# A two-layer hybrid decoder on eight cores: where the second layer's first two weight units land, how the opening takes its square roots, and how the result leaves

## The chip, the cores and the metric

The kernel runs as one program on the 8 cores of a Trainium2 chip. Each core computes 64 of the 512 output rows, and for that each of them computes the whole first layer. The metric is the device time of one execution on the slowest core, in microseconds (us). The engines are TensorE (PE, with its weight loads PEld), VectorE (DVE), ScalarE (ACT), GpSimd (POOL) and SyncE (SP), which issues the transfers.

## The reference, cut to what matters

```python
def rmsnorm(x, g):
    return x * lax.rsqrt(jnp.mean(x * x, axis=-1, keepdims=True) + RMS_EPS) * g

# layer A: gated linear attention, 4 heads, chunks of 64
proj = h @ w_in                        # q, k, v, z, lr
log_a = jax.nn.log_sigmoid(lr @ w_gate_up + b_gate) / 16
b = jnp.cumsum(gi, axis=2)             # running sums of the log gates
o = (causal attention of q, k, v with decay exp(b_t - b_s))
o = rmsnorm(o, g_out) * jax.nn.silu(z);  x = x + o @ w_out

# layer B: three groups of dilated window attention over keys and values
# projected once from rmsnorm(x, kv_norm), merged by their log sums
kv = (rmsnorm(x, kv_norm) @ w_kv)
o = (sum over groups) * jax.nn.silu(z);  x = x + o @ w_out
return rmsnorm(x, final_norm)
```

SEQ is 512, D_MODEL 1024, all in float32. x is (1, 512, 1024).

## The kernel before, in words

**Arithmetic.** Accurate products are made of three passes (`product`, L1475): each operand is split into a rounded part (`hi`, ScalarE, L636) and a remainder (`lo`, VectorE, L952).

**Opening (up to the first head).** x comes in four blocks of 128 rows, which TensorE transposes into `hT` (two tensors of 128 x 8 x 512, the rounded rows and their remainders; 2 MB each). ScalarE takes the sums of squares (`squares`). VectorE makes the four roots per partition with an integer start value and three Newton steps (`root_steps`, 12 small instructions, L981). It then makes the gate inputs from the logits and the roots (L1042), ScalarE takes exp and ln of them (L699 to L701), VectorE finishes the log gates (L1052). Meanwhile TensorE makes the first head's q and k (`features_out`). It spreads the roots over all partitions by a product of ones with four diagonals (L1048, L1570), which VectorE copies out (L1055), and sums the log gates along the rows by a product with a triangle (L1576), once all four blocks are there. ScalarE copies the sums to `bT` (L705). The first value unit of head 0 is split (L702, L1222) before the head begins.

**First layer.** Four heads (`head`), each with value, gate and output units of 1 MB that go through two raw slots. `hT` is read last by the gate (z) product of the last head; the output products after it read other tensors. PSUM has four banks for projections (`PJ`) and four for attention (`AT`); each has a written plan of who empties it (`PJ_PRO`, `AT_PRO`, ...), from which the numbers to wait for are counted.

**Second layer.** Its weights are 44 units of 2 MB. `USED` is the order in which TensorE reads them: first the query units `U_Q0` (four, products q0p0 and q0p1), then `U_Q1`, the absorbed key units `U_WK`, and so on. A unit has a place (`PLACE`), of which there are 11: 0 to 2 in `arena`, 3 to 5 in `wstore`, 6 and 7 in `arena_f`, 8 (`BIG`) in `big`, 9 and 10 (`H_HI`, `H_LO`) in the memory of `hT`. SyncE issues the loads in the order `LOADS`, each behind a wait for the last reader of its place (`load_big`, L534; L570 to L588). The first three are issued within the last head once the attention tables are done, the fourth a little later. Six places turn as a ring; 6 and 7 are used once, early; 8, 9 and 10 once, at the end. SyncE works strictly in order, so a load behind a wait holds back all that follow. Between two of these loads it issues eight small transfers that gather this core's rows (`OWN_ROWS_AHEAD_OF`, L581).

After the first layer, the rows of `x1` are normalised and turned into `hT` again (`transposed`, L661, by ScalarE; `transposed_lo`, L989, by VectorE), while TensorE runs the first query product. The class products (`class_by_parts`, L1821) read weights that ScalarE casts (`class_weights_hi`, L839) and VectorE takes the remainder of (L1303).

**Tail.** Two output column halves are added to `x_own` (L1434), squares are summed over both (L938, L1959), a root is taken, and SyncE sends the result as two transfers (L595).

Of the kernel before, what the change touches and what calls it, by code (L numbers as in the profile page):

```python
# [64 lines left out]
PJ_PRO, AT_PRO = ["D", None] * 2, ["D"] * 14 + ["A"] * 4  # L65
# [20 lines left out]
PRO = adds(PJ_PRO, AT_PRO, [1, 1], dv=RSQ + 1)  # L86
# [67 lines left out]
EARLY = {0: 0, 1: 1, 2: 2, 3: 6, 4: 3, 5: 4, 6: 5, 7: 7}  # L154
# [3 lines left out]
def places():  # L158

    place = {USED[n]: p for n, p in EARLY.items()}  # L160
    free = [EARLY[n] for n in range(len(EARLY)) if EARLY[n] not in (6, 7)]
    for u in USED[len(EARLY):]:
        if u == U_V1 + 3:
            free.remove(5)
        if u in LATE:
            place[u] = LATE[u]
            continue
        place[u] = free.pop(0)
        free.append(place[u])
    return place  # L170
# [3 lines left out]
OWN_ROWS_AHEAD_OF = next(u for u in LOADS[4:] if any(PLACE[w] == PLACE[u] for w in LOADS[:LOADS.index(u)]))  # L174
# [115 lines left out]
def trunk(nc, x, front_in, w_gate_up, gate_bias_in, w_qk, w_first, w_second, final_norm, masks, core_consts, out):  # L290
    ctx = ExitStack()
    with ctx:
# [141 lines left out]
        dv = sem("dv")  # L434
        dp, dph, dpl = sem("dp"), sem("dph"), sem("dpl")
# [90 lines left out]
        def _(sp):  # L526
# [43 lines left out]
            for u in LOADS[4:]:  # L570
                if not units_before(u):
                    if PLACE[u] == BIG:
                        sp.wait_ge(t_full, T_USES.nth("pt7"))
                    elif PLACE[u] in (H_HI, H_LO):
                        sp.wait_ge(t_full, T_USES.nth("ph33"))
# [18 lines left out]
            for half in range(2):  # L594
                sp.dma_start(out[:, 512 * half:512 * (half + 1)], x_own[half * OWN:(half + 1) * OWN, :]).then_inc(out_done, 16)  # L595
# [3 lines left out]
        def _(pool):  # L599
            pool.memset(ones, 1.0).then_inc(ones_set, 1)  # L600
            pool.wait_ge(ones_set, 1)
            pool.tensor_copy(ones_r, ones).then_inc(ones_set, 1)

# [31 lines left out]
        def _(act):  # L635
            def hi(c, k, unit):  # L636
# [7 lines left out]
                for m in range(2):  # L644
# [51 lines left out]
            hi(c, 1, FIRST_QK[1])  # L696
            for b in range(NB):
# [3 lines left out]
                nc.scalar.activation(gate[:, b, :], gate[:, b, :], ACT.Ln, bias=1.0).then_inc(u_ln, 1)  # L701
            hi(c, 2, v_a(0, 0))  # L702
# [240 lines left out]
            nc.scalar.activation(rstd[:, 0:1], nwt[:, 1:2], ACT.Exp, scale=-0.5).then_inc(root_log, 1)  # L943

        @block.vector
        def _(dve):
# [89 lines left out]
            root_steps(c, 0, DM)  # L1036
            nc.vector.tensor_copy(r_x, rstd)
            nc.vector.tensor_scalar(r_x_half, rstd, 0.5, None, ALU.mult)
            lo(c, 1, FIRST_QK[1])
            for b in range(NB):  # L1040
# [6 lines left out]
            for b in range(NB):  # L1047
                ins = nc.vector.tensor_scalar(root_diag[:, b, :], ident, rstd[:, b:b + 1], None, ALU.mult)  # L1048
            ins.then_inc(dv, 1)
            for b in range(NB):  # L1050
# [3 lines left out]
            dve.wait_ge(at_full, KC + 6)  # L1054
            nc.vector.tensor_copy(root_row, AT[1][:, :]).then_inc(at_fd, 1)  # L1055
            dve.wait_ge(at_fd, KC + 6)
# [192 lines left out]
            nc.vector.tensor_copy(r_row[:, :], o[:, 0:P]).then_inc(g_fd, 1)  # L1249
            transposed_lo(c, 0, KC, 4)  # L1250
# [184 lines left out]
            dve.wait_ge(ss_done, 2)  # L1435
            dve.wait_ge(fn_in, 32)
            nc.vector.scalar_tensor_tensor(out=x_own[:, :], in0=x_own[:, :], scalar=-1.0, in1=fnorm, op0=ALU.mult,
# [11 lines left out]
            nc.vector.tensor_scalar(x_own[:, :], x_own[:, :], r, None, ALU.mult).then_inc(y_done, 1)  # L1449

        @block.tensor
        def _(pe):
# [113 lines left out]
            pe.wait_ge(dv, c("dv", RSQ + 1))  # L1566
# [5 lines left out]
            pe.wait_ge(lg_done, NB)  # L1572
            for h in range(GH):
                o = att(c, AT_PRO, KC + 6 + h)
                for b in range(NB):
                    ins = nc.tensor.matmul(o[:, b * P:(b + 1) * P], lgate[:, b, h * P:(h + 1) * P], tri,  # L1576
# [457 lines left out]
```

## Time and profile before

| | us |
|---|---|
| median of 3 runs | 666.61 (665.62 to 753.06) |
| the profiled execution | 663.49 |
| its span on the slowest core (core 0) | 661.6 |
| spans of cores 0 to 7 | 661.6, 656.9, 656.1, 660.3, 661.3, 657.2, 661.3, 655.9 |
| TensorE busy, core 0 | 641.2 (97%) |
| VectorE, ScalarE, GpSimd busy | 377.7, 245.2, 72.9 |
| moved by DMA | 127.29 MB, 192 GB/s over the span |

Busy time is the time in which an engine has an instruction at work. A matmul's end is modelled, so a busy TensorE is not TensorE at its peak, and at half the clock it counts as busy too: the granted clock has to be read beside it. Line numbers (L1478) are those of the kernel before; "PE PJ L1478" is TensorE writing bank PJ at that line. In a wait "A <- B", A waited for B. Times in the views count from the start of the core's span.

### The profile page before, as it was taken

The page shows a single profiled execution, that of the slowest core. Times are in us where ns is not written, and L with a number is a line of the kernel's source. Part 1 is how long each engine was busy: PE and PEld are TensorE (multiplying, and loading weights), DVE is VectorE, ACT ScalarE, POOL GpSimd, SP SyncE. Part 2 cuts the span into 40 slices and gives each one's busy share as a digit, 9 for nine tenths or more (in the row PEclk, how much of TensorE's full clock was granted, in tenths as well). Part 3 has the DMA queues.
Part 4 walks back from the last instruction along what each step waited for, and adds up shares of the span by engine and source line. Part 5 has one row for each costly group of instructions (what it writes and reads, how often), then busy time and mean ns, then how long its engine had stood idle before and what let it go on. Part 6 is the DMA issues. An engine that isn't in the chain of part 4 may idle for free.

```text
span 661.6 us, 10838 instructions; the slowest of 8 cores (655.9 to 661.6 us)
## 1 busy us (share of the span) xinstructions
PE 641.2 (97%) x4500; PEld 500.6 (76%) x4500; DVE 377.7 (57%) x839; ACT 245.2 (37%) x454; POOL 72.9 (11%) x80
## 2 busy tenths in 40 slices
PE   4999999999999999999999999999998999999996
PEld 4778888888888888888888876668675855559784
DVE  4886567668276866478654766362716647823111
ACT  5666254235262442453424415120314533623000
POOL 0033000150000430003300001051600000000000
PEclk9999999999999999999999999999997999999998
DMA  7412015210133121041329666999999999999780
GB/s 220 170 64 96 33 64 208 95 69 33 33 127 128 63 97 33 18 174 65 124 97 306 236 254 209 333 340 346 342 338 345 343 346 340 339 333 357 262 301 17
DMA packets 12833, 127.29 MB, mean 192 GB/s; under 512 B 1552, under 2 KB 1680, under 8 KB 4080
## 3 DMA queue, kind: packets, MB, share of 16 engines
q1 hardware_dynamic: 12784, 126.59, 56.3%
q8 instruction: 36, 0.59, 0.3%
q14 instruction: 13, 0.11, 0.0%
HBM read 126.06 MB, written 0.26 MB: 191 GB/s over the span
## 4 chain that ended last, share of the span: by engine, by line
PE 81%; DMA 9%; DVE 6%; POOL 2%; ACT 1%; issue 1%; SPq 0%; DVEq 0%
PE PJ L1478 49%; PE AT L1478 9%; DMA arena<-in_w_second 8%; PE PJ L1727 5%; PE AT L1599 3%; PE PJ L1710 2%; PE PJ L1942 2%; PE PJ L1930 2%; POOL x L631 2%; PE PJ L1792 1%; DMA x<-in_x 1%; PE PJ L1739 1%; PE AT L1620 1%; DVE arena_w L1309 1%; DVE big L1354 1%; PE AT L1576 1%
## 5 line engine op out<-in xcount | busy, mean ns | idle before, releaser
L1478 PE MATMUL PJ<-wstore_r,hT_hi 128*128 128x512 f32 x512 | 159.8, 393 | 0.0
L1478 PEld LDWEIGHTS PJ<-wstore_r,hT_hi 128*128 128x128 f32 x512 | 94.6, 188 | 19.0
L646 ACT ACTIVATE wstore_r<-wstore,front 128x128 fp32r<-128x128 f32 (+2 forms) x144 | 78.0, 619 | 65.9 <-PE PJ L1478 65.9
L1478 PE MATMUL PJ<-wstore_r,hT_lo 128*128 128x512 f32 x256 | 99.9, 390 | 0.0
L1478 PE MATMUL PJ<-wstore_r,arena_r 128*128 128x512 f32 x400 | 96.6, 395 | 0.0
L961 DVE SCALAR_TENSOR_TENSOR wstore_r<-wstore,front,wstore_r 128x128 fp32r<-128x128 f32 (+2 forms) x144 | 86.5, 661 | 12.8 <-ACT wstore_r L646 12.7
L1478 PEld LDWEIGHTS PJ<-wstore_r,arena_r 128*128 128x128 f32 x400 | 75.1, 188 | 17.7 <-DVE x L1074 0.2
L612 POOL TENSOR_TENSOR arena<-arena 128x256 f32<-128x256 f32 x28 | 26.6, 951 | 275.9 <-ACT arena L739 229.8
L1074 DVE TENSOR_TENSOR x<-PJ,x 128x512 f32<-128x512 f32 x64 | 42.8, 687 | 23.7 <-PE PJ L1478 23.5
L1478 PEld LDWEIGHTS PJ<-wstore_r,hT_lo 128*128 128x128 f32 x256 | 48.0, 188 | 10.3
L1478 PE MATMUL PJ<-hT_hi,wstore_r 128*128 128x512 f32 x128 | 41.0, 392 | 0.0
L1108 DVE TENSOR_TENSOR arena<-arena 128x256 f32<-128x256 f32 x56 | 23.1, 456 | 10.7 <-PE AT L1599 8.5
L1478 PE MATMUL AT<-arena_r 128*128 128x512 f32 x120 | 27.9, 389 | 0.0
L1478 PEld LDWEIGHTS PJ<-hT_hi,wstore_r 128*128 128x128 f32 x128 | 24.0, 188 | 5.0
L827 ACT ACTIVATE arena_r<-x 128x512 fp32r<-128x512 f32 x16 | 10.1, 632 | 46.9 <-POOL x L631 46.9
L734 ACT ACTIVATE arena<-arena 128x512 f32<-128x512 f32 x28 | 17.6, 627 | 26.6 <-POOL arena L613 26.6
L1599 PEld LDWEIGHTS AT<-arena 128*64 128x64 f32 (+6 forms) x224 | 24.4, 176 | 2.8 <-issue 1.4
L1478 PEld LDWEIGHTS AT<-arena_r 128*128 128x128 f32 x120 | 22.5, 188 | 4.7
L1128 DVE COPY_PREDICATED arena<-cst,AT 64x64 f32<-64x64 int32 (+6 forms) x112 | 18.1, 246 | 13.8 <-issue 13.5
L631 POOL TENSOR_TENSOR x<-x,front 128x512 f32<-128x512 f32 x16 | 21.5, 1376 | 38.9 <-DVE x L1275 38.9
L970 DVE TENSOR_SCALAR small<-small 128x4 f32<-128x4 f32 x6 | 1.0, 169 | 43.3 <-ACT scr L769 42.9
L1478 PE MATMUL PJ<-hT_lo,wstore_r 128*128 128x512 f32 x64 | 24.9, 389 | 0.0
(249 smaller groups left out, 1024.9 us busy)
## 6 DMA issues: line engine op xcount, KB each, us to landing
arena<-in_w_second SPq DMA_DIRECT2D x21, 2048.0 KB, 20.9
wstore<-in_w_second SPq DMA_DIRECT2D x18, 2048.0 KB, 22.2
wstore<-in_w_first SPq DMA_DIRECT2D x24, 1024.0 KB, 4.8
wstore<-in_w_qk SPq DMA_DIRECT2D x8, 512.0 KB, 3.5
arena_f<-in_w_second SPq DMA_DIRECT2D x2, 2048.0 KB, 18.7
hT_store<-in_w_second SPq DMA_DIRECT2D x2, 2048.0 KB, 13.1
x<-in_x SPq DMA_DIRECT2D x4, 512.0 KB, 7.6
big<-in_w_second SPq DMA_DIRECT2D x1, 2048.0 KB, 21.3
```

The lines of the kernel that those rows point to most:

```text
L612: pool.tensor_tensor(d[:, :, 0, :], ref, v[:, :, 0, :], ALU.subtract)
L631: pool.tensor_tensor(absorbed_raw(h), absorbed_raw(h), gain[:, G_KV:G_KV + KC].unsqueeze(2).to_broadcast([P, KC, OWN]), ALU.mult).then_inc ...
L646: ins = nc.scalar.activation(dst[:, j, :], src[:, j, :], ACT.Copy, scale=gain[:, unit[3] + j:unit[3] + j + 1])
L734: nc.scalar.activation(ee[:, i % 2, :], ee[:, i % 2, :], ACT.Exp).then_inc(lve, 1)
L961: ins = nc.vector.scalar_tensor_tensor(out=dst[:, j, :], in0=src[:, j, :], scalar=gain[:, unit[3] + j:unit[3] + j + 1], in1=h[:, j, :], op ...
L1074: nc.vector.tensor_tensor(o, PJ[(tile + t) % 4][:, :], o, ALU.add).then_inc(pj_fd, 1)
L1108: ins = nc.vector.tensor_tensor(d, s, e, ALU.mult)
L1128: ins = nc.vector.copy_predicated(atd[s, b, :].rearrange("p (n u l) -> p n u l", u=2, l=L)[:, :, 1, :], m[s].rearrange("p (n u l) -> p n u ...
L1478: ins = nc.tensor.matmul(out_ap, stat_[a], mov[b], start=start and i == 0, stop=stop and i == 2)
L1599: ins = nc.tensor.matmul(o[s, b * 64:b * 64 + 64].rearrange("p (n l) -> p n l", l=LEVELS[i]), d[:, s], q, start=True, stop=True)
L1710: ins = nc.tensor.matmul(o[half_rows(half), :], lhs[:, k, 0:OWN], w[:, k % KHALF, 512 * half:512 * (half + 1)], start=k == 0, stop=k == KC ...
L1727: ins = nc.tensor.matmul(o[QUAD * q:QUAD * (q + 1), 256 * s:256 * (s + 1)], lhs[:, k, QUAD * s:QUAD * (s + 1)], w[:, k % KHALF, cols], sta ...
```

## The change

Five edits are made together.

1. Units 0 and 1 of `USED` (both of `U_Q0`) get the places 9 and 10, in the memory of `hT`, and are the fifth and sixth loads; they wait for the last head's z product. The others move up by two places, and two more units are loaded before the ring is used again. The gather of own rows moves to the third load that reuses a place. VectorE's copy of the second set of rows waits for the product that reads unit 1.
2. The roots of the opening: VectorE makes the variance, ScalarE ln and exp(-0.5 ln), VectorE one Newton step. ScalarE's and VectorE's work on the second q/k unit is split in halves around it.
3. The four diagonals become one product on GpSimd; the copy of the spread roots goes from VectorE to ScalarE.
4. Gate inputs and log gates are interleaved, and the sums of heads 0 to 2 are run block by block as the log gates come; head 3 follows.
5. The tail: the product with the final gain is written to `stage` and no longer waits for the squares; ScalarE issues the second half of the result.

```diff
@@ -62,7 +62,7 @@
...
-PJ_PRO, AT_PRO = ["D", None] * 2, ["D"] * 14 + ["A"] * 4
+PJ_PRO, AT_PRO = ["D", None] * 2, ["D"] * 13 + ["A"] * 5
 PJ_HEAD, AT_HEAD = ["D"] * 8 + ["D", None] * 2 + ["D"] * 16, ["D"] * 18 + [None] * 2
@@ -83,7 +83,7 @@
...
 PER_HEAD = dict(dp=1, dph=1, dpl=1, dv=RSQ + 3, lvd=NL, lve=NL + 1, lvq=NL, bh=1, at_hi=2, ats=1, qd=1, sq=4, vh=4, th=4, oth=4)
-PRO = adds(PJ_PRO, AT_PRO, [1, 1], dv=RSQ + 1)
+PRO = adds(PJ_PRO, AT_PRO, [1, 1], dv=4)
@@ -151,14 +151,14 @@
...
 LATE = {U_V0 + 3: BIG, U_OUT: H_HI, U_OUT + 1: H_LO}
-EARLY = {0: 0, 1: 1, 2: 2, 3: 6, 4: 3, 5: 4, 6: 5, 7: 7}
+EARLY = {2: 0, 3: 1, 4: 2, 5: 6, 0: H_HI, 1: H_LO, 6: 3, 8: 4, 9: 5, 7: 7}
 LOADS = [USED[n] for n in EARLY] + USED[len(EARLY):]
...
     place = {USED[n]: p for n, p in EARLY.items()}
-    free = [EARLY[n] for n in range(len(EARLY)) if EARLY[n] not in (6, 7)]
+    free = [EARLY[n] for n in range(len(EARLY)) if EARLY[n] < 6]
     for u in USED[len(EARLY):]:
@@ -171,7 +171,7 @@
...
 PLACE = places()
-OWN_ROWS_AHEAD_OF = next(u for u in LOADS[4:] if any(PLACE[w] == PLACE[u] for w in LOADS[:LOADS.index(u)]))
+OWN_ROWS_AHEAD_OF = [u for u in LOADS[4:] if any(PLACE[w] == PLACE[u] for w in LOADS[:LOADS.index(u)])][2]
@@ -432,6 +432,7 @@
...
         dv = sem("dv")
+        root_seed, diag_set = sem("root_seed"), sem("diag_set")
         dp, dph, dpl = sem("dp"), sem("dph"), sem("dpl")
@@ -568,11 +569,11 @@
...
             for u in LOADS[4:]:
-                if not units_before(u):
-                    if PLACE[u] == BIG:
-                        sp.wait_ge(t_full, T_USES.nth("pt7"))
-                    elif PLACE[u] in (H_HI, H_LO):
-                        sp.wait_ge(t_full, T_USES.nth("ph33"))
+                if u in LATE:
+                    sp.wait_ge(t_full, T_USES.nth("pt7" if PLACE[u] == BIG else "ph33"))
+                elif not units_before(u):
+                    if PLACE[u] in (H_HI, H_LO):
+                        sp.wait_ge(pj_full, c("pj_full", LAST["ends"][3]))
                     elif PLACE[u] == 3:
@@ -591,8 +592,7 @@
...
             sp.wait_ge(y_done, 1)
-            for half in range(2):
-                sp.dma_start(out[:, 512 * half:512 * (half + 1)], x_own[half * OWN:(half + 1) * OWN, :]).then_inc(out_done, 16)
+            sp.dma_start(out[:, 0:512], x_own[0:OWN, :]).then_inc(out_done, 16)
             sp.wait_ge(out_done, 32)
@@ -600,6 +600,10 @@
...
             pool.tensor_copy(ones_r, ones).then_inc(ones_set, 1)
+            pool.wait_ge(front_landed, 16)
+            pool.wait_ge(dv, 4)
+            pool.tensor_tensor(root_diag[:, :, :], ident.unsqueeze(1).to_broadcast([P, NB, P]),
+                               rstd.unsqueeze(2).to_broadcast([P, NB, P]), ALU.mult).then_inc(diag_set, 1)
@@ -633,7 +637,7 @@
...
         def _(act):
-            def hi(c, k, unit):
+            def hi(c, k, unit, halves=(0, 1)):
@@ -641,7 +645,7 @@
...
                 half = unit[1] // 2
-                for m in range(2):
+                for m in halves:
                     for j in range(m * half, (m + 1) * half):
@@ -693,12 +697,19 @@
...
             squares((3,), 0)
-            hi(c, 1, FIRST_QK[1])
+            hi(c, 1, FIRST_QK[1], (0,))
+            act.wait_ge(dv, 1)
+            nc.scalar.activation(nwt, var, ACT.Ln).then_inc(root_seed, 1)
+            act.wait_ge(root_seed, 1)
+            nc.scalar.activation(rstd, nwt, ACT.Exp, scale=-0.5).then_inc(root_seed, 1)
+            hi(c, 1, FIRST_QK[1], (1,))
             for b in range(NB):
...
                 nc.scalar.activation(gate[:, b, :], gate[:, b, :], ACT.Ln, bias=1.0).then_inc(u_ln, 1)
+            act.wait_ge(at_full, KC + 6)
+            nc.scalar.activation(root_row, AT[1][:, :], ACT.Copy).then_inc(at_fa, 1)
             hi(c, 2, v_a(0, 0))
@@ -941,6 +952,8 @@
...
             nc.scalar.activation(rstd[:, 0:1], nwt[:, 1:2], ACT.Exp, scale=-0.5).then_inc(root_log, 1)
+            act.wait_ge(y_done, 1)
+            act.dma_start(out[:, 512:1024], x_own[OWN:2 * OWN, :]).then_inc(out_done, 16)
@@ -1033,27 +1046,37 @@
...
             dve.wait_ge(sq_done, NB)
-            root_steps(c, 0, DM)
-            nc.vector.tensor_copy(r_x, rstd)
-            nc.vector.tensor_scalar(r_x_half, rstd, 0.5, None, ALU.mult)
-            lo(c, 1, FIRST_QK[1])
-            for b in range(NB):
+            link(c, 0, root_step(0, ss, var, rstd, nwt, DM))
+            lo(c, 1, FIRST_QK[1], (0,))
+            dve.wait_ge(root_seed, 2)
+            link(c, 1, nc.vector.tensor_tensor(nwt, rstd, rstd, ALU.mult))
+            link(c, 2, nc.vector.scalar_tensor_tensor(out=nwt, in0=nwt, scalar=-0.5, in1=var, op0=ALU.mult, op1=ALU.mult))
+            link(c, 3, nc.vector.scalar_tensor_tensor(out=rstd, in0=nwt, scalar=1.5, in1=rstd, op0=ALU.add, op1=ALU.mult))
+
+            def gate_input(b):
                 dve.wait_ge(at_full, KC + 2 + b)
...
                                         ALU.bitwise_and).then_inc(u_abs, 1)
-            for b in range(NB):
-                ins = nc.vector.tensor_scalar(root_diag[:, b, :], ident, rstd[:, b:b + 1], None, ALU.mult)
-            ins.then_inc(dv, 1)
-            for b in range(NB):
+
+            def log_gate(b):
                 dve.wait_ge(u_ln, b + 1)
...
                                                in1=gate[:, b, :], op0=ALU.min, op1=ALU.subtract).then_inc(lg_done, 1)
-            dve.wait_ge(at_full, KC + 6)
-            nc.vector.tensor_copy(root_row, AT[1][:, :]).then_inc(at_fd, 1)
-            dve.wait_ge(at_fd, KC + 6)
+
+            gate_input(0)
+            gate_input(1)
+            lo(c, 1, FIRST_QK[1], (1,))
+            gate_input(2)
+            log_gate(0)
+            gate_input(3)
+            for b in range(1, NB):
+                log_gate(b)
+            nc.vector.tensor_copy(r_x, rstd)
+            nc.vector.tensor_scalar(r_x_half, rstd, 0.5, None, ALU.mult)
+            dve.wait_ge(at_fa, 1)
@@ -1247,6 +1270,7 @@
...
             nc.vector.tensor_copy(r_row[:, :], o[:, 0:P]).then_inc(g_fd, 1)
+            dve.wait_ge(g_full, G_USES.nth("q0p0"))
             transposed_lo(c, 0, KC, 4)
@@ -1432,9 +1456,10 @@
...
                 nc.vector.tensor_tensor(x_own[:, w], PJ[G_USES.at(name) % 4][:, 0:256], x_own[:, w], ALU.add).then_inc(x2_done, 1)
-            dve.wait_ge(ss_done, 2)
+            dve.wait_ge(x2_done, 2)
             dve.wait_ge(fn_in, 32)
-            nc.vector.scalar_tensor_tensor(out=x_own[:, :], in0=x_own[:, :], scalar=-1.0, in1=fnorm, op0=ALU.mult,
+            dve.wait_ge(t_full, T_USES.nth("ot1"))
+            nc.vector.scalar_tensor_tensor(out=stage[:, 0, :], in0=x_own[:, :], scalar=-1.0, in1=fnorm, op0=ALU.mult,
                                            op1=ALU.mult).then_inc(xf_done, 1)
@@ -1446,7 +1471,7 @@
...
             dve.wait_ge(xf_done, 1)
-            nc.vector.tensor_scalar(x_own[:, :], x_own[:, :], r, None, ALU.mult).then_inc(y_done, 1)
+            nc.vector.tensor_scalar(x_own[:, :], stage[:, 0, :], r, None, ALU.mult).then_inc(y_done, 1)
@@ -1563,19 +1588,23 @@
...
             features_out(c, PJ_PRO, 1, FIRST_QK[1], 2)
-            pe.wait_ge(dv, c("dv", RSQ + 1))
+            pe.wait_ge(diag_set, 1)
             pe.wait_ge(ones_set, 1)
...
             ins.then_inc(at_full, 1)
-            pe.wait_ge(lg_done, NB)
-            for h in range(GH):
-                o = att(c, AT_PRO, KC + 6 + h)
-                for b in range(NB):
-                    ins = nc.tensor.matmul(o[:, b * P:(b + 1) * P], lgate[:, b, h * P:(h + 1) * P], tri,
-                                           start=True, stop=True)
-                ins.then_inc(at_full, 1)
+            sums = [att(c, AT_PRO, KC + 6 + h) for h in range(GH - 1)]
+            for b in range(NB):
+                pe.wait_ge(lg_done, b + 1)
+                for h, o in enumerate(sums):
+                    ins = nc.tensor.matmul(o[:, b * P:(b + 1) * P], lgate[:, b, h * P:(h + 1) * P], tri, start=True, stop=True)
+                    if b == NB - 1:
+                        ins.then_inc(at_full, 1)
+            o = att(c, AT_PRO, KC + 9)
+            for b in range(NB):
+                ins = nc.tensor.matmul(o[:, b * P:(b + 1) * P], lgate[:, b, 3 * P:4 * P], tri, start=True, stop=True)
+            ins.then_inc(at_full, 1)
```

## Rows read from the trace of the kernel before

**Rows 1.** A line of the page: its head

```profile
span 661.6 us, 10838 instructions; the slowest of 8 cores (655.9 to 661.6 us)
```

**Rows 2.** Waits of TensorE, core 0, whole span (us in total, times, longest us)

```profile
PE PJ L1478 <- DVE arena_w L1309: 3.2, 1, 3.2
PE AT L1576 <- DVE big L1052: 1.2, 1, 1.2
PE PJ L1478 <- DVE wstore_r L1309: 0.8, 1, 0.8
```

**Rows 3.** Waits of TensorE, core 4, whole span

```profile
PE PJ L1478 <- DVE arena_w L1309: 4.2, 2, 2.5
```

**Rows 4.** Chain of waits, core 0, second layer (start us, us, what)

```profile
472.29 27.75 DMA arena<-in_w_second
500.06 1.92 ACT hT_hi L853
502.00 2.30 DVE arena_w L1309
...
548.33 1.92 ACT arena_r L853
```

**Rows 5.** Stretches of core 0: us, engines' busy us, then granted clock, DMA share, GB/s

```profile
376.00:382.00 6.00, 6.00 (x27) 4.87 (x26) 4.89 (x6) 3.16 (x4) 0.00 (x0) 1.00 0.00 0
440.00:500.00 60.00, 59.80 (x872) 44.54 (x868) 25.90 (x36) 11.73 (x18) 19.49 (x15) 1.00 1.00 341
504.40:510.40 6.00, 5.96 (x14) 4.71 (x15) 5.47 (x5) 3.71 (x2) 0.00 (x0) 0.51 1.00 339
```

**Rows 6.** The same view of core 5

```profile
530.00:560.00 30.00, 28.07 (x124) 15.98 (x121) 19.30 (x43) 8.49 (x13) 0.00 (x0) 0.89 1.00 347
```

**Rows 7.** Timeline of TensorE, core 5 (start us, us, what, idle before)

```profile
546.63 0.77 PE L1478 MATMUL PJ<-arena_r 128*128 128x512 f32 x1 [1.93 <-DVE arena_w L1309]
```

**Rows 8.** Timeline of SyncE's issues, core 0 (start us, us over all issues)

```profile
382.29 18.06 SPq L541 DMA_DIRECT2D wstore<-in_w_second  x3
...
402.67 5.28 SPq L586 DMA_DIRECT2D x_own<-arena_f  x8
```

**Rows 9.** Timeline of TensorE, core 0, at the readers that free places

```profile
364.46 7.14 PE L1478 MATMUL PJ<-wstore_r,arena_r 128*128 128x512 f32 x30
...
403.45 5.39 PE L1727 MATMUL PJ<-arena,arena_f 128*32 128x256 f32 x96
...
418.84 3.64 PE L1727 MATMUL PJ<-arena_f,own_cst 128*32 128x256 f32 x64
...
541.14 2.00 PE L1842 MATMUL AT<-x,arena_f 128*128 128x64 f32 x16
```

**Rows 10.** Timeline of ScalarE, core 0, before the class casts

```profile
487.41 1.06 ACT L837 ACTIVATE arena_r<-arena_f 128x1024 fp32r<-128x1024 f32 x1 [2.09 <-PE AT L1478]
```

**Rows 11.** Timeline of all engines, core 0, opening

```profile
32.24 2.49 DVE L1052 SCALAR_TENSOR_TENSOR big<-big 128x512 f32<-128x512 f32 x4
...
34.78 3.84 PE L1576 MATMUL AT<-front,big 128*128 128x128 f32 x32 [1.25 <-DVE big L1052]
```

**Rows 12.** Timeline of VectorE, core 0, first head

```profile
45.26 3.51 DVE L961 SCALAR_TENSOR_TENSOR wstore_r<-wstore,front,wstore_r 128x512 fp32r<-128x512 f32 x4
...
56.07 2.81 DVE L961 SCALAR_TENSOR_TENSOR wstore_r<-wstore,front,wstore_r 128x512 fp32r<-128x512 f32 x4 [1.92 <-ACT wstore_r L646]
```

**Rows 13.** Timeline of GpSimd, core 0

```profile
410.33 1.28 POOL L619 TENSOR_TENSOR own_cst<-arena_f,r_row 128x512 f32<-128x512 f32 x1 [86.05 <-DVE r_row L1249]
```

**Rows 14.** Timeline of all engines, core 0, tail

```profile
655.95 0.69 DVE L1437 SCALAR_TENSOR_TENSOR x_own<-x_own,own_cst 128x512 f32<-128x512 f32 x1 [0.57 <-ACT scr L938]
655.97 0.38 PE L1959 MATMUL AT<-small,own_cst 128*128 128x1 f32 x2 [0.75 <-ACT scr L938]
...
656.75 0.20 ACT L941 ACTIVATE small<-small 128x1 f32<-128x1 f32 x1 [0.83 <-DVE small L1441]
...
658.26 1.17 SPq L595 DMA_DIRECT2D out_y<-x_own  x2
```

## The prediction

> **What bounds the kernel now.** I began with the cores [rows 1]: core 0 ends last at 661.6 us, the first at 655.9. The waits of TensorE [rows 2] say why. From 40 us to the tail it is out of work for more than 0.3 us at two places alone on core 0, both in the second layer's class products: 3.2 us for VectorE's remainders at 504 us, 0.8 us at 569. Ahead of that stand the load of x, the opening's transposes and 1.2 us for the log gates. So busy time bounds the kernel, and what can be won are stalls, the half clock behind them, and the tail. I then followed the 3.2 us back in the chain of waits [rows 4]: VectorE from 502.00, ScalarE from 500.06, and before that a transfer issued at 472.29 that landed 27.75 us later. One 2 MB unit (2.097 MB) at the 341 GB/s of the stretch 440 to 500 us [rows 5] takes 6.15 us, so some four others stood ahead of it: a backlog. The stretch behind the stall [rows 5] has a granted clock of 0.51 for 6 us (the 1.2 GHz level), though TensorE is busy in it. The SyncE queue [rows 8] and the stretches of the DMA [rows 5] show where the backlog could be cut: from 376 to 382 us nothing is moved, because no place is free, and from 412 us on the engines are never empty.
>
> **Part 1, two units into the first layer's rows.** It takes nothing out of the transfers; it lets two start earlier. They wait for the last head's z product, which ends at 364.46 [rows 9]. SyncE issues nothing from 361 us to 382.29 [rows 8], so their two issues delay nothing. The early four units are under way until about 375 (zero from 376, [rows 5]); then 2 x 6.15 puts the new ones at about 387. Their reader, the first query product, starts at 403.45 [rows 9]: 16 us of room. Places 3, 4, 5 and 7 are filled at 382.29, 388.8 and 400.4 as before, with two later units among them. The ring's next issue, which was at 408.00, now waits for the unit read until 418.84 [rows 9]. At 400 us two units are still to be moved, until about 414, so the DMA idles some 5 us of the 12.3 that it was ahead. The eight row transfers (5.28 us of SyncE, [rows 8]) now stand ahead of one unit that could start at 425.8 and starts at 427.6; it is needed in the absorptions after 461 us, so that is hidden.
> From the ring's reuse on, the places come free by the same reads. The unit of the stall is issued at 472.29 in both orders, now behind about two units instead of four: the eight units issued from 418.84 to 450 and the two at 465 and 469, at 6.15 each, end by my count at about 469 and 481, so it lands at about 488, between 485 (nothing ahead) and 494 (half of the lead lost). ScalarE is free at 488.5 [rows 10], its cast and VectorE's take 1.92 + 2.30 [rows 4], and TensorE, which started at 504.44 after 3.17 us of waiting, comes free at 501.27. Even at 494 the product starts in time. Gain: 3.17 us of stall, and 6 us at 0.51 of the clock are another 2.9 us [rows 5]. What is late next: the casts of the value units. In the chain the one at 548.33 waited for its transfer [rows 4]; its other condition, the score product of the row at 541.14, is done at 543.1 [rows 9]. With TensorE 6.1 us earlier it could start at 537. I have its transfer landing at about 536, so the room is small, but VectorE then has the remainders at 543.4 and TensorE asks for them at about 546. The 0.8 us at 569 goes too, since VectorE's run from 550 starts with that cast. Sum 6.9 us on core 0. Core 5 has no stall at 504, but 1.9 us at 546.6 and a clock of 0.89 over 530 to 560 [rows 6, 7], which is worth 1.9 + 3.3 = 5.2 us: the same cause one unit later.
> VectorE's rows copy now waits for the end of the first query product, 413.35 in TensorE's timeline, instead of 411.09. Its four instructions of 0.62 each then end at 415.9, and TensorE's second group of transposes, which reuses their banks from 415.19 every 0.48 us, needs the last at 416.6: no stall, with 0.7 us of room. If not, at most 2.3 us.
>
> **Part 2, the opening.** Before, VectorE does 12 steps of 0.2 us from 22.21, then remainders, gate inputs, four diagonals (0.87) and only then the four log gates, 32.24 to 34.73; TensorE idles 1.25 us until 34.78 and then needs 3.84 for the sums [rows 11]. After, I step it through: variance to 22.4; ScalarE's half (1.2), Ln and Exp (0.2 each, as in the tail, [rows 14]) to 23.8; half of the remainders to 24.4; three steps to 25.0; two gate inputs at 1.12 to 27.3; the other half of the remainders to 28.4, wanted by TensorE at 29.6; then input, log, input to 31.3 and the last three logs to 33.3. TensorE has its broadcast from 32.38 to 33.54 and runs the 16 sums without a gap to 37.38 instead of 38.62: 1.24 us. The four VectorE diagonals become one GpSimd product. Its nearest row is 1.28 us for 128x512 [rows 13], so it is done at 26.4, under TensorE's work; without that cover it costs its 1.3 us. Against the gain: ScalarE now copies the root row (0.6) and begins the first value unit at 34.2 instead of 32.97. Its first half is at VectorE by 35.5, remainders by 37.0, against TensorE at 37.38: 0.4 us of room. The first level's factors, now ready at about 42.75, come 0.4 us earlier, while TensorE wants them at 42.9 instead of 44.1. Bounds: nothing, if one of these slips, to 1.25. I take 1.2.
> VectorE beside GpSimd is slower in one row: 3.51 us for four remainders, where four cost 2.81 alone [rows 12]. That bound, 0.7 us, would eat the room and cut the gain to 0.9. The Trainium skill, "SBUF — State Buffer", section "Who interferes with whom", says that VectorE is kept out by GpSimd's reads only where it has two inputs in SBUF; by it the gate input under the GpSimd product, with one operand in PSUM, loses nothing. I keep 1.2 with 0.9 in the range.
>
> **Part 3, the tail.** The scaled product (0.69) no longer waits for the second sum of squares: it starts after VectorE's own 655.39 instead of 655.95, so the 1/n step starts when the small matmul is done, 656.35, instead of 656.65 [rows 14]: 0.3 us. The second half of the result goes out on ScalarE's queue. SyncE's two issues take 1.17 us [rows 14], so the second starts 0.58 earlier if ScalarE's issue costs what one of SyncE's does. No row shows an issue of ScalarE. At 1.17 it wins nothing, at three times SyncE's 0.58 it loses 0.6. Taken: 0.55, from -0.6 to 0.6; its work is the same kind as SyncE's, and the landing stays.
>
> **Sum.** Core 0: 6.9 + 1.2 + 0.85 = 8.9, so 661.6 becomes 652.7; core 5 becomes 657.2 - 5.2 - 2.0 = 650.0; cores 3, 4 and 6 (660.3 to 661.3; core 4 alone waited 4.2 us, [rows 3]) come between. So core 0 stays the last. The profiled execution was 663.49, 1.9 us over its span: 654.6 after. The median of the runs, 666.61, is 3.1 us above the profiled one; taken off there, 8.9 give 657.7. I forecast **657.7 us**, 1.3% less.
>
> **Rivals.**
> 1. The supply stall stays, whole or half: the DMA idles longer around 414 to 419 or moves less than 341 GB/s in scattered issues. For: from 400.4 to 418.84 no new unit is issued, and the queue runs dry in it. Against: ScalarE idle for 11.6 us before 500.06, of which only 3.2 + 4.2 are needed. Then only 2 us of parts 2 and 3 and up to half of part 1 are left: 661 to 664.6. Chance 0.13.
> 2. The timed executions lose more to supply than the profiled one, which is 3.1 us faster than their median; then the change takes that too: 651 to 655. For: the cores differ by 5.7 us by such stalls. Chance 0.12, of which a third lies beyond 2%.
> 3. The opening gains nothing and its new tightness gives a small stall with a half-clock stretch: 1.2 + 3 back, 660 to 662. Against: 1.25 us of idleness at 33.5 left the clock at 1.00. Chance 0.06.
> 4. Slower: the two units start too late. Their issue stands ahead of all others in SyncE's queue; if it passes not at 364.5 but only when the products after it end, at 400, then six units start there, the first lands after 406 and the second at 412, and TensorE stops at 403.45 for 9 us; at half clock for 6 us that is 12 us, the 504 stall returns (6.9 not gained), and 666.6 + 12 - 2 = 677. It decides once the second unit lands later than 403.45 + 8 or so. Against: nothing after 364.46 reads those rows. Chance 0.04; with whatever else is worse 0.05.
>
>
> **Chances.** Forecast 0.64, its own range 655.5 to 660.5. Range over the cases: 654 to 663.5. Over 2% (13.3 us, about what a measurement of this kernel tells from no change) faster: a third of rival 2, 0.04 to 0.05. Slower by over 2% (above 679.9): the far end of rival 4, 0.02. Within: 0.93.
>
> **What would show it.** DMA at work in 376 to 387 us, idle near 414 to 418; two landings before 390; the first class cast at 488 to 490 and no TensorE wait near 501, clock 1.00 in that stretch; the cast of the first value unit no longer released by a transfer; sums ending at 37.4; result issues side by side. It is wrong if TensorE waits at 403, if the 504 stall stays, or if a new wait stands at 29, 37, 43 or 415 us.

## The result, and the profile after

The changed kernel takes **0.9881 of the time of the kernel before, 95% interval 0.9846 to 0.9916**; of 666.12 us, the median of before in this comparison, that is 658.2 us, against the 657.7 forecast. Its profiled execution took 657.22 us with a span of 655.4 (before 663.49 and 661.6, [rows 1]). A second comparison gave 0.9857 (0.983 to 0.9884). The ratios are used, not the raw median of the changed kernel (685.55 us), because in three of the four executions behind that median two cores of one die ran at a lower granted clock and took longer, up to 692.4 us.

The first view is the spans and clocks of the cores, after:

```profile
core 0: 650.7 us, clock 0.997
core 1: 654.4 us, clock 0.996
core 2: 655.3 us, clock 0.994
core 3: 651.0 us, clock 0.998
core 4: 655.1 us, clock 0.995
core 5: 650.6 us, clock 0.999
core 6: 655.4 us, clock 0.997
core 7: 649.5 us, clock 0.998
```

Core 0 went from 661.6 to 650.7 and is no longer last; 1.8 us of that is a better start and not the change (see below). The cores now stand in two groups, 649.5 to 651.0 and 654.4 to 655.4. The mean over the cores fell from 658.8 to 652.8, by 6.1 us, and the slowest by 6.2. The next view, ScalarE's casts of core 0 and, behind the "...", of core 2, has start, duration and, in brackets, the idle time and its releaser:

```profile
487.25 3.72 ACT L864 ACTIVATE hT_hi<-wstore 128x2048 fp32r<-128x2048 f32 x2 [2.25 <-DMA wstore<-in_w_second]
...
537.70 3.71 ACT L864 ACTIVATE arena_r<-arena 128x2048 fp32r<-128x2048 f32 x2 [5.17 <-DMA arena<-in_w_second]
...
490.29 3.72 ACT L864 ACTIVATE hT_hi<-wstore 128x2048 fp32r<-128x2048 f32 x2 [5.00 <-DMA wstore<-in_w_second]
...
540.66 3.71 ACT L864 ACTIVATE arena_r<-arena 128x2048 fp32r<-128x2048 f32 x2 [7.83 <-DMA arena<-in_w_second]
```

The first class cast of core 0 starts at 487.25 instead of 500.06 [rows 4]: the 3.2 us wait of TensorE at 504 us is gone, and so are the shorter ones of the other cores there. The cast of the first value unit starts at 537.70 instead of 548.33 and is still released by a transfer. On core 2 it comes at 540.66, and TensorE waits. These are TensorE's first value products, of core 0 and then of core 2, and some stretches of core 2 (columns: us, busy PE, PEld, DVE, ACT, POOL, granted clock, DMA share, GB/s):

```profile
543.27 0.50 PE L1503 MATMUL PJ<-arena_r 128*128 128x512 f32 x1
...
545.04 0.76 PE L1503 MATMUL PJ<-arena_r 128*128 128x512 f32 x1 [1.41 <-DVE arena_w L1333]
```

```profile
412.00:420.00 8.00, 8.00 (x136) 5.42 (x136) 5.32 (x11) 2.06 (x4) 0.00 (x0) 1.00 0.32 111
440.00:500.00 60.00, 59.80 (x844) 44.75 (x834) 29.12 (x37) 17.15 (x20) 16.32 (x12) 1.00 1.00 341
490.00:530.00 40.00, 40.00 (x336) 28.71 (x330) 24.33 (x19) 21.79 (x18) 0.00 (x0) 1.00 1.00 343
545.00:555.00 10.00, 9.96 (x28) 7.40 (x29) 9.64 (x27) 2.05 (x6) 0.00 (x0) 0.69 1.01 340
530.00:570.00 40.00, 38.59 (x163) 22.77 (x159) 28.69 (x67) 15.44 (x23) 0.00 (x0) 0.91 1.00 341
```

Core 0 asks at 543.27 and finds its operand; core 2 would have asked at 543.63 and gets it at 545.04. Behind that wait part of the 10 us runs at the 1.2 GHz level (mean clock 0.69; 0.91 over 40 us is 3.6 us lost). Cores 1, 4 and 6 wait 1.22, 0.86 and 0.55 us at the same place, cores 1 and 6 another 0.80 and 0.77 at 562 to 563; the other four wait for nothing there. Each wait is short, but they fall on the four last cores.

The lead of the transfers is read from one stretch, the 130 us from the issue of the two units to the class casts. Core 0 before, then core 0 after:

```profile
360.00:490.00 130.00, 129.44 (x1513) 95.12 (x1515) 72.04 (x120) 33.42 (x56) 25.12 (x18) 1.00 0.88 299
```

```profile
360.00:490.00 130.00, 129.44 (x1562) 94.33 (x1564) 69.89 (x117) 35.49 (x57) 25.10 (x18) 1.00 0.92 313
```

14 GB/s more over 130 us are 1.8 MB: 0.87 of a unit, or 5.3 us at 341 GB/s. On core 2 it is 300 and 314. Two units were started early, and 1.1 of them given back while the ring waited: behind the last early load SyncE issues nothing for 18 us (core 0), and 412 to 420 us runs at 111 GB/s on core 2 (above).

```profile
396.93 0.43 SPq L542 DMA_DIRECT2D arena_f<-in_w_second  x1
415.62 3.78 SPq L542 DMA_DIRECT2D arena<-in_w_second  x2
```

The casts agree roughly: over the eight cores the value cast starts at 545.1 on average before (542.3 to 548.3) and at 539.5 after (535.8 to 542.7), 5.7 us earlier; the first class cast 7.5 us earlier (496.5, 489.0). Not all of that is the units'. The second layer's fourth load, which no edit moves, is itself issued 1.4 us earlier on average (352.3, 350.8), by the opening and by the start. Counted from that issue the value cast comes 4.2 us sooner (192.9, 188.6).

The opening after, core 6:

```profile
26.27 1.04 POOL L605 TENSOR_TENSOR arena<-front,small 128x512 f32<-128x512 f32 x1 [24.98 <-DVE small L1054]
26.95 0.66 DVE L1061 TENSOR_SCALAR big<-big 128x512 int32<-128x512 int32 x1
...
28.30 0.43 DVE L1061 TENSOR_SCALAR big<-big 128x512 int32<-128x512 int32 x1
...
33.27 1.06 PE L1595 MATMUL AT<-arena 128*128 128x128 f32 x8
34.16 2.84 PE L1601 MATMUL AT<-front,big 128*128 128x128 f32 x24
36.84 1.06 PE L1606 MATMUL AT<-front,big 128*128 128x128 f32 x8
37.77 0.71 PE L1503 MATMUL PJ<-wstore_r,hT_hi 128*128 128x512 f32 x2
```

Broadcast, three heads' sums, the fourth's and the head's first product follow with no bracket between them: no wait. From 20 to 100 us TensorE is busy 80.00 us on every core, where it was 78.10 to 78.75. The 1.25 us for the log gates are gone on all cores. On cores 3, 4 and 6, which were among the late ones, another 0.6 to 0.7 us is gone, a wait for VectorE's diagonals at L1570 that core 0 did not have. The prediction, worked out on core 0, does not contain it. It stood there before on core 4:

```profile
PE AT L1570 <- DVE arena L1048: 0.6, 1, 0.6
```

The tail after, core 6:

```profile
649.65 0.42 ACT L949 ACTIVATE scr<-x_own 128x256 f32<-128x256 f32 x1 [1.15 <-DVE x_own L1458]
649.65 0.69 DVE L1462 SCALAR_TENSOR_TENSOR arena_f<-x_own,own_cst 128x512 f32<-128x512 f32 x1
...
650.63 0.16 DVE L1466 TENSOR_SCALAR small<-AT 128x1 f32<-128x1 f32 x1 [0.29 <-PE AT L1988]
...
652.33 0.53 SPq L595 DMA_DIRECT2D out_y<-x_own  x1
652.33 0.57 ACTq L956 DMA_DIRECT2D out_y<-x_own  x1
```

The product starts beside the square, and both issues are at 652.33. From the issue to the end of the span it takes 3.07 to 3.20 us on the eight cores, 3.15 on average; before it took 3.35.

### The profile page after: what moved, and what is told of

It reads as the page before. It is cut to its first block, busy times and chain, and to the rows that moved or that the text cites. A ratio compares the mean times of both kernels' runs of the same rounds, so it can differ in the third digit from the quotient of the medians.

```text
span 655.4 us, 10836 instructions; the slowest of 8 cores (649.5 to 655.4 us)
## 1 busy us (share of the span) xinstructions
PE 638.0 (97%) x4500; PEld 501.9 (77%) x4500; DVE 375.9 (57%) x826; ACT 245.8 (38%) x457; POOL 73.4 (11%) x81
## 4 chain that ended last, share of the span: by engine, by line
PE 86%; DMA 5%; DVE 4%; POOL 3%; ACT 1%; issue 0%; POOLq 0%; SPq 0%; DVEq 0%
PE PJ L1503 51%; PE AT L1503 11%; PE PJ L1756 6%; DMA arena<-in_w_second 4%; PE AT L1628 3%; POOL x L635 3%; PE PJ L1739 2%; PE PJ L1971 2%; PE PJ L1959 2%; DMA x<-in_x 1%; PE PJ L1768 1%; PE AT L1649 1%; DVE arena_w L1333 1%; DVE big L1378 1%; PE AT L1560 1%; PE AT L1907 1%
```

## The experiments

**The question.** My theory A: the units move the time, the opening adds a little, the tail nearly nothing, and what is left at 545 us is still the supply. Its rivals: the opening's earlier chain does most of it; or the wait at 545 us is VectorE's own.

**1. The units alone.** Before, with the changes of `EARLY`, `free`, the waits of L570 to L588, `OWN_ROWS_AHEAD_OF` and VectorE's wait for q0p0.

```diff
-EARLY = {0: 0, 1: 1, 2: 2, 3: 6, 4: 3, 5: 4, 6: 5, 7: 7}
+EARLY = {2: 0, 3: 1, 4: 2, 5: 6, 0: H_HI, 1: H_LO, 6: 3, 8: 4, 9: 5, 7: 7}
```

> Only the move of the two query units (places, order of loads, the gather of own rows later, VectorE's extra wait); opening and tail as before. Theory A (supply): nearly all of the gain is here. No TensorE wait at 504 us on core 0, first class cast about 10 us earlier than before (at 488 to 493 us against 494 to 500), clock 1.00 there; what remains is a wait of up to 1.5 us at the first value unit (about 546 us) on some cores. Slowest span 655 to 658, some 1.7 us above the changed kernel's, time 5 to 8 us under the kernel before. Theory B (the opening made the difference by moving everything earlier, the units only relabel a wait): slowest span 659 to 661, time within 2 us of before.

Measured: 0.9905 (0.9885 to 0.9926), 6.3 us of 666. No core waits at 501 us any more, and the class casts start at 488.5 to 495.2. The value unit is later than in the changed kernel, and core 7, the last (660.6 us), waits longest:

```profile
549.98 0.76 PE L1479 MATMUL PJ<-arena_r 128*128 128x512 f32 x1 [2.67 <-DVE arena_w L1310]
...
530.00:570.00 40.00, 37.33 (x155) 20.75 (x156) 27.88 (x57) 12.35 (x18) 0.00 (x0) 0.91 1.00 340
```

So the stall at 504 went with this edit alone, and most of the gain is here. The remaining loss of core 7 is 2.7 us of wait and 3.6 us of clock. The size rests on the ratio of the timed executions: in the one trace of each the slowest core falls by only 1.0 us (661.6, 660.6, above the 655 to 658 expected) and the mean over the cores by 2.9. The value cast starts at 542.3 on average, 2.9 us earlier than before (3.6 counted from the fourth load), and the bytes of 360 to 490 us are 313 GB/s for 300, which is 4.8 us. So the lead by the units alone is some 3 to 5 us.

**2. The opening alone.** Before, with edits 2, 3 and 4 of the change.

```diff
-            root_steps(c, 0, DM)
...
+            link(c, 0, root_step(0, ss, var, rstd, nwt, DM))
...
+            nc.scalar.activation(rstd, nwt, ACT.Exp, scale=-0.5).then_inc(root_seed, 1)
```

> Only the opening (roots by ln, exp and one step, GpSimd's diagonals, sums by blocks). Theory A: TensorE's 1.25 us wait for the log gates is gone, the sums end at about 37.4 us instead of 38.6 relative to the same load of x, and since the transfers of the second layer are issued by TensorE's reads, these 1.2 us reach the end: 1 to 1.5 us less, waits at 504 and 546 us stay as before. Theory B (the end is set by the transfers alone, which do not come earlier): 0 us, the later waits grow by what the opening gives.

Measured: 0.9969 (0.9954 to 0.9983), 2.1 us. The 1.25 us wait is gone on all cores. The interval holds the forecast of 1.2 us (0.9982) at its edge; the 1.9 us that the opening gives on cores with the second wait, for the diagonals, lies nearer to what was measured. Does the time saved meet a supply that does not come earlier? These are TensorE's waits on core 5 (in total, times, longest):

```profile
PE PJ L1500 <- DVE arena_w L1331: 8.4, 2, 5.2
PE AT L1567 <- DMA x<-in_x: 7.2, 2, 7.0
```

It waited 1.9 us for those remainders before [rows 6, 7]. That looks like yes, but the trace of the next experiment, whose opening is the old one, has 8.6 us of these waits on core 7 and 7.9 on core 1. So two traces do not show that the opening lengthens them, and the 2.1 us of the timed executions say that its gain arrives. What the trace does show: core 5 took 663.2 us and core 0 658.1, so which core pays changes, and the slowest of this kernel still has the supply stall.

**3. The tail alone.** Before, with edit 5.

```diff
-            dve.wait_ge(ss_done, 2)
+            dve.wait_ge(x2_done, 2)
...
+            act.dma_start(out[:, 512:1024], x_own[OWN:2 * OWN, :]).then_inc(out_done, 16)
```

> Only the tail: product with the final gain ahead of the squares, second half of the result on ScalarE's queue. Theory A: 0.3 us from the product, and from the queues 0.2 to 0.6 us; from the result in memory of the core to the end of the span 3.05 us instead of 3.34. 0.5 us less in time. Theory B (a second queue costs its set-up in the time around the span): time over span more than 1.9 us, total 0 or slower.

Measured: 0.9994 (0.9977 to 1.0011): nothing that can be told from none. The trace shows the same order as above. From VectorE's last addition to the result's issue it takes 3.15 us (660.23 to 663.38, core 7), where before took 3.30; from the issue to the end 3.15 on average for 3.35. By the trace that is 0.35 us, less than the timed executions can tell.

The three parts give -6.3, -2.1 and -0.4 us, together -8.8; the whole gave -7.9 and -9.5. They add up within their intervals, each of which reaches 1 to 2.3 us to either side.

**4. Less supply.** The changed kernel, with the second half of the columns of two key units not loaded (2.1 MB less, 6.2 us of transfer). Those columns are then computed from older data.

```diff
-                sp.dma_start(ring[PLACE[u]], w_second[u]).then_inc(w_in[PLACE[u]], 16)
+                n = UE if u in (U_K1 + 2, U_K1 + 3) else 2 * UE
+                sp.dma_start(ring[PLACE[u]][:, 0:n], w_second[u][:, 0:n]).then_inc(w_in[PLACE[u]], 16)
```

> The changed kernel, with only half of the columns of two units loaded (third and fourth class key unit, 2.1 MB less in all; what those products give is not the reference's). Theory A (the wait that is left at the first value unit, about 545 us, on the slower cores comes from the supply): the value unit's cast starts 4 to 6 us earlier, released by TensorE and not by a transfer, no wait at 545 us on any core, the slowest span 650 to 652. Theory C (the wait comes from the order of ScalarE's and VectorE's own work): it stays at 0.5 to 1.5 us and the slowest span at 654 to 656.

Measured, by its trace: the value cast starts at 533.6 to 539.4, no core waits at 545 us, and on cores 0 to 5 the clock there is 1.00. On cores 0, 3, 5 and 6 it is TensorE that releases the cast now (on the other four still a transfer, but in time); core 0:

```profile
535.51 3.71 ACT L865 ACTIVATE arena_r<-arena 128x2048 fp32r<-128x2048 f32 x2 [1.38 <-PE AT L1872]
```

So the wait at 545 is the supply's, and VectorE keeps up. The spans of cores 0 to 5 are 650.4 to 655.0, where 650 to 652 was expected of the slowest; cores 6 and 7 took 666.2 and 666.9 at a mean clock of 0.97 and are left out. That core 2 still took 655.0 has another cause, the load of x at the start:

```profile
PE AT L1571 <- DMA x<-in_x: 9.0, 3, 6.0
```

The cores waited 6.7 to 9.7 us for x, and the granted clock of core 2 is 0.88 over the first 20 us. In the changed kernel too: core 4 starts its low-rank product at 16.52, core 5 at 14.10. These 2.4 us, the 0.86 of wait and 1.6 us of lost clock (0.96 over 40 us) sum to 4.9 us; 4.5 lie between the two spans.

**5. Own rows first.** The changed kernel, with the row transfers back at the first reuse.

```diff
-OWN_ROWS_AHEAD_OF = [u for u in LOADS[4:] if any(PLACE[w] == PLACE[u] for w in LOADS[:LOADS.index(u)])][2]
+OWN_ROWS_AHEAD_OF = [u for u in LOADS[4:] if any(PLACE[w] == PLACE[u] for w in LOADS[:LOADS.index(u)])][0]
```

> The changed kernel with the gather of own rows back ahead of the first load that reuses a place (at about 403 us, where SyncE has nothing else to issue) instead of ahead of the third. Theory A (supply sets what is left at the first value unit): the rows' 0.26 MB leave the full stretch and the load after them starts 2 us earlier, so the casts of the first class key unit and of the first value unit start 0.5 to 1.5 us earlier beside the changed kernel's on cores with a like opening, waits at 545 us shrink by as much; time 0 to 1.5 us less. Theory C (what is left is ScalarE's and VectorE's order): no change of the waits. Rival: the rows now stand before the reload and disturb the last landings ahead of the query products: 0 to 1 us more.

Measured: 0.985 (0.9816 to 0.9884), against 0.9857 of the changed kernel on the same chip. No difference that these runs can tell. Five cores wait 0.7 to 2.4 us at the value unit, in the changed kernel four cores 1.6 to 2.4. I had expected casts 0.5 to 1.5 us earlier and up to 1.5 us less time; the value cast came at 540.95 on average, against 539.5 and 539.7 in the two traces of the changed kernel. Moving the rows is not what the change lives on.

**6. One unit.** The changed kernel, with only the first unit in the rows' memory.

```diff
-EARLY = {2: 0, 3: 1, 4: 2, 5: 6, 0: H_HI, 1: H_LO, 6: 3, 8: 4, 9: 5, 7: 7}
+EARLY = {1: 0, 2: 1, 3: 2, 4: 6, 0: H_HI, 5: 3, 6: 4, 8: 5, 7: 7}
```

> The changed kernel with only one unit in the first layer's rows (the first one; the second takes ring place 0 and nine units are loaded ahead of the ring's reuse instead of ten). Theory A (the lead in supply is what is bought, 6 us a unit): the first class cast starts 3 to 6 us later than with two (492 to 497 us), the value unit's cast at about 542 to 547 us, all cores wait 1 to 3 us for it, the slowest span 657 to 660. Theory B (one unit is enough to cover the wait at 504, the second is idle weight): span and waits as with two.

Measured: 0.9898 (0.9863 to 0.9932). All eight cores wait at the value unit, 0.9 to 2.9 us. Core 7 after this edit:

```profile
376.00:382.00 6.00, 6.00 (x27) 4.68 (x27) 5.53 (x7) 1.15 (x2) 0.00 (x0) 1.00 0.42 137
408.00:420.00 12.00, 12.00 (x205) 7.64 (x208) 7.04 (x13) 2.96 (x6) 2.31 (x1) 1.00 0.84 259
```

With one unit 408 to 420 us runs at 259 to 325 GB/s on the cores, with two at 139 to 190. That is the diminishing return: the second unit fills 376 to 388, and most of what it fills is lost at 412 to 420, where no place is free. Over 360 to 490 us the eight cores average 300 GB/s before, 311 with one unit and 314 with two: the first unit brings 1.4 MB of its 2.1, the second 0.4. By the ratios the second is still worth 2.7 us (the intervals overlap a little), by the value casts 2.3 (542.0, 539.7).

**7. Block by block alone.** Before, with the sums' loop of the change only.

```diff
-            pe.wait_ge(lg_done, NB)
...
+            for b in range(NB):
+                pe.wait_ge(lg_done, b + 1)
```

> The kernel before, with only the log gates' sums run block by block. By the rows before, VectorE's logs end at 32.9, 33.5, 34.1 and 34.7 us, so TensorE's wait of 1.25 us goes here already; the sums then end at 37.4 us, and the first value unit's first half (37.9 us) is late next: 0.5 us of wait there. Theory A: 0.6 to 0.8 us of the opening's 1.2 come from this edit, the rest from the roots and the GpSimd product, which bring VectorE's work forward. Theory B (the new roots are what removes the wait): the 1.25 us stay.

Measured: 0.9991 (0.997 to 1.0013). On core 1 the 1.25 us wait is gone and another stands behind the sums:

```profile
36.10 0.70 PE L1478 MATMUL PJ<-wstore_r,hT_hi 128*128 128x512 f32 x2 [1.01 <-DVE wstore_r L961]
```

I had taken this edit for more than half of the opening's gain. It only hands the wait on to the remainders of the first value unit: 1.25 less 1.01 is 0.2 us. What makes them early is that VectorE was relieved of eight of the twelve root steps, the diagonals and the root row. The gain needs both: in the changed kernel the last log gate is still done 0.2 to 0.5 us after TensorE begins the sums (31.81 against 31.32 on core 0), which only the sums block by block hide. That the roots with the old loop would lose just this much is worked out from the trace; no run shows it.

**8. The changed kernel once more**, in the same comparison as 5 to 7.

> The changed kernel once more, beside the others of this call. Theory A: cores end between 649 and 656 us by when x lands at the start (up to 2 us) and by a wait of up to 1.5 us with a half-clock stretch at the first value unit; ratio to before 0.985 to 0.990. Theory B (its first profile was a lucky one): waits at the class products of 2 us and more, slowest span above 658.

Measured: 0.9857 (0.983 to 0.9884). Now cores 0, 3, 4 and 6 are late (654.1 to 656.9) and wait 1.6 to 2.4 us at the value unit; 1, 2, 5 and 7 don't (650.2 to 651.0). It is the same split on other cores, so it is no property of core 0 or 2.

## Why the prediction held, and where it didn't

**The time and its main cause held.** 657.7 was forecast and 658.2 came; the stall at 504, the largest term, left with the units alone, which gave 6.3 us of the time against 6.9 forecast. Several steps behind the sum did not hold, and part of the close fit is luck.

**Transfers.** Right: 336 GB/s over 376 to 382 us on core 0, where nothing had moved [rows 5]; no wait at 403 or 415; the DMA at 74 GB/s over 412 to 418; clock 1.00 over 490 to 530; the first class cast of core 0 at 487.25 for 488 (on the eight cores 485.7 to 492.1). **Mis-sized: the lead.** I subtracted 12.3 us, then found that 5 are idled away, and still put the value unit's landing at 536, the full 12.3 ahead of 548.3. The lead that arrives is 5.3 us by bytes and 4.2 by casts counted from the fourth load. Core 0's cast gained 10.6 us, of which 3.5 are core 0 itself running earlier (fourth load at 353.77 before, 350.31 after), and it had been the latest; core 2, with its cast at 542.50 before, gained 1.8. I followed one unit on one core and took its delay for the size of the backlog.

**"The cast of the first value unit no longer released by a transfer": missed.** It still is, on all cores, and on four of them (in both executions) TensorE waits. I had TensorE ask at about 546. That fits core 0's time of before less the 6.1 us of part 1 alone:

```profile
552.71 0.47 PE L1478 MATMUL PJ<-arena_r 128*128 128x512 f32 x1
```

It came at 543.27, 9.4 us earlier, as the opening's 1.25 us and 2.2 us of start (told below) come on top. Cores 0, 2, 3 and 5 ask at 543.1 to 543.6, core 7 at 542.0, cores 1, 4 and 6 at 544.8 to 546.5. ScalarE's first half and VectorE's take 4.38 us (540.66 to 545.04), so on core 2 any cast after 539.2 is late. The stall was named as the next one, but given room that it does not have.

**"So core 0 stays the last": missed.** Core 0 ended at 650.7 for 652.7. The 2 us between are the start, not a term of the change: core 0 had half-clock stretches in its first 20 us before and none after, 0.09 of 20 us or 1.8 us, and 0.3 us less idleness. Before, then after:

```profile
0.00:20.00 20.00, 11.35 (x47) 9.03 (x48) 10.11 (x27) 11.15 (x23) 0.70 (x6) 0.91 0.74 217
```

```profile
0.00:20.00 20.00, 11.69 (x55) 9.58 (x56) 11.10 (x28) 12.54 (x25) 0.70 (x6) 1.00 0.79 227
```

The prediction took core 0's span as given; part of it was that execution's. Core 5 ended at 650.6 for 650.0. Cores 4 and 6, for which I worked out nothing, became only 6.2 and 5.9 us shorter. The slowest core's gain in the profiled execution is 6.2 us, not 8.9; the timed executions, 7.9 and 9.5, lie around the sum. That the total fits owes something to luck: the profiled execution of before was a mild one. In the trace of the tail alone, which keeps the old order of loads, the cores wait 3.6 to 8.6 us for the class products' remainders, in the trace of before 1.9 to 4.2.

**Opening.** 1.2 us were forecast, and the 1.25 us wait is gone on every core; the sums end without a gap, and VectorE's remainders are in time. The wait for the diagonals on three late cores was overlooked, so the part was sized too small for them (1.9 us). GpSimd's product took 1.04 us for 1.28, hidden as said. One detail: the gate input beside it lost nothing (0.75 against 0.74), but the absolute value that follows it, which also starts while GpSimd's product runs, took 0.65 to 0.66 us against 0.43, on all eight cores. That cost 0.23 us, inside the room. The prediction took only the case of two inputs in SBUF. The Trainium skill, "SBUF — State Buffer", section "Who interferes with whom", says that a `tensor_scalar` can also enter a mode that takes the port pair shared with GpSimd. The trace agrees.

**Tail.** The product ahead gives 0.15 to 0.17 us, not 0.3. Two ends were read wrong. Before, the 1/n step began at 656.56 and not at 656.65, where the product's own time ends; and it cannot begin at the end of TensorE's small product but a little later (650.63 for 650.59 on core 6):

```profile
656.56 0.15 DVE L1441 TENSOR_SCALAR small<-AT 128x1 f32<-128x1 f32 x1
```

From the small product's start to this step it took 0.59 us before and takes 0.42 now. The second queue starts its half 0.5 us earlier, but both halves then take longer: SyncE's lands after 2.4 us and ScalarE's after 2.7, where the two of before took 2.3 in the median (core 6 after, core 0 before). From issue to end 0.20 us are won on average (3.35, 3.15), not 0.55. The Trainium skill, "DMA: Bandwidth & Descriptors", section "Issuing engines are not separate DMA queues", says that a second issuing engine saves only the time that it takes to start the transfer. The trace agrees, and shows more than half of that given back.

**The rivals.** Rival 1 (the stall stays whole or half) is out at 504; what it says of supply came true a step later, at 545. Rival 2 (the timed executions gain more, 651 to 655 us) did not come: the ratios give 658.2 and 656.6 of 666.12, and only the lower end of the second interval, 654.8, touches it; that these executions stall more than the profiled one is what it had right. Rival 3: there is no wait at 29, 37 or 43 us. Rival 4: nothing waits at 403.

## What to carry to other kernels

A backlog is sized by the bytes moved in a long stretch before and after, not by how late one unit is on the worst core; an early transfer is worth what the ring does not idle away afterwards. Where a wait is removed, put the consumer of the next one at its undisturbed time, and work that sum for every core near the top, since the last core is then another. Before a core's span is used as the base, its first 20 us are worth a look: a slow start belongs to that execution. Splitting a wait block by block gains only as much as the engine behind it is early too.

## What the runs showed that I had not expected

- Cores that run the same program on the same data split into two groups some 4 us apart, and the groups change members between executions: 1, 2, 4, 6 late in one, 0, 3, 4, 6 in the next. Three causes are seen: the load of x (waits of 6.0 to 9.7 us in the traces of the changed kernel and of less supply), a clock of 0.91 over the first 20 us on some cores (1 and 6 in the first trace, 3 in the second), and the value unit's wait, on some with the lower clock behind it. In both traces, and in that of before (0, 3, 4, 6), exactly one core of each pair 0 and 1, 2 and 3, 4 and 5, 6 and 7 is late. Why, and why the transfers of some cores are later, is open.
- A wait of 1.4 us at 545 us brought the clock down (0.69 over 10 us, core 2), one of 1.2 on core 1 at the same place did not (1.00 over 530 to 570), one of 2.4 us on core 0 of the units alone did not (1.00 over 530 to 640), and the 1.25 of before at 33 us did not either. So the length of the wait alone does not decide it.
- An issue of 128 KB takes 0.53 us on SyncE and 0.57 on ScalarE; side by side neither takes longer than the 0.58 of one of before [rows 14].
